# Gate products of a decoder layer divided by tokens between decode, stick-breaking and dilated attention

## The chip, the core and the metric

The kernel runs on one core of one Trainium2 chip. The time is the device time of one execution in microseconds (us); lower is better. One launch computes the whole layer for 1024 prompt tokens and 8 decoding tokens.

## What is computed

Only the part around the change is shown. `z` is one projection of the normalized tokens; its last 2048 columns are the two gates.

```python
u = rmsnorm(x, g_mix)
z = u @ w_in                                   # q/k/v of 12 dilated heads, q/k/v of 8 stick-breaking heads, ga, gb
oa = combine_groups([dilated(q, k, v, win, dil, slopes) for win, dil in ((128, 1), (512, 4), (2048, 16))])
ob = stick_breaking(q, k, v, ...)              # suffix sums of -softplus(z) in place of a softmax
x  = x + (sigmoid(ga) * (oa @ w_oa) + sigmoid(gb) * (ob @ w_ob)) @ w_out
```

After it come the experts (32, two for each token) and a per-layer embedding, which the change does not touch.

## The kernel before

All engines are programmed by hand with semaphores. The program is a row of stages, each a block at whose end the engines meet: norm, `project` (q, k, v of all heads), `decode_and_gates` (attention of the 8 decoding tokens), `stick_and_gates` (prompt, stick-breaking), `dilated` (prompt, dilated heads), `merge`, and then residual, route, experts and finish.

Products of full precision are made of three: weights and tokens are cut into a high and a low part (ScalarE copies into the rounded type, VectorE subtracts), and TensorE multiplies low by high, high by low and high by high. `uh` and `ul` are the parts of all 1032 tokens. A *chunk* is 128 of the 2048 gate columns; there are 16. A *group* is one chunk for 344 tokens (`NS`, a third): 8 blocks of 1024 inputs by three products, `M` = 24 matmuls of 128x344, accumulated in one bank, and then moved out by ScalarE to `gate` and by a DMA to `gT`, which `merge` reads. A chunk has 3 groups, so there are 48 groups. None of them is needed before `merge`; they are there to fill TensorE while other engines work on attention. For each chunk 512 KB of weights are loaded (`gw`) and cut once (`gwh` by ScalarE, `gwl` by VectorE; the function is called `cut` in every stage).

`decode_and_gates` computes chunks 0 to 5, one group in each of its 18 steps. At given steps each engine does a piece of the decoding: `D_SCORES_T` = 6, `D_VALUES` = 8, the scores of the stick-breaking part on VectorE at steps 8 to 11, their transposes at 13, `S_VALUES` = 16, the outputs at 18.

`stick_and_gates` computes chunks 6 to 15. It has 71 steps of a pipeline over 64 units (head pair, block of 128 queries, head). `fills` spreads the 720 gate matmuls: 72 of them (one chunk, `CHUNK`) in the first four steps on top of an even share of about 9 in every step.

`dilated` holds no gate products. It has two head pairs (`PAIRS`) of 16 units each: units 0 to 7 are the blocks of the dense window, 8 to 15 those of the two strided ones, whose queries and keys are read with a stride. A unit goes through four pieces of work at fixed distances in steps. `scores(a)`: TensorE multiplies, VectorE adds the bias and takes the maximum (L1070). At `EXP_LAG` = 18 ScalarE takes the exponential (L1014), at `TURN_LAG` = 19 TensorE transposes (L911) and VectorE and ScalarE copy one head each to `pT` (L1053, L1007), at `VALUE_LAG` = 20 TensorE multiplies by the values (L949), and at `EVICT_LAG` = 21 the result is added up. The second pair's scores start four steps after the last of the first pair. Before the exponentials of a pair can start, the maxima of all its units are sent through memory to be put into another order (`classes_out`, L853 and L855): a wait at step 17 (`at_joint`), and again at step 37. At the very end the sums take the same way (L963) and the result is multiplied by the inverse (L1097). In each step an engine does its pieces in the order in which the code has them, and nothing is reordered. Two banks `O[0]`, `O[1]` take the values by turns, and the operands of both pairs have their own memory and are all loaded at the start.

## Time and profile before

| | us |
|---|---|
| median of 3 runs | 2022.81 (2019.29 to 2024.43) |
| the profiled execution, its own time | 2021.45 |
| its span, first to last instruction | 2019.8 |
| project, start of the first and of the last product | 37.4 and 402.8 |
| decode_and_gates, first gate product to last copy | 416.3 to 513.1 |
| stick_and_gates, first scores to last gate moved out | 514.8 to 806.4 |
| dilated, first load issued to final multiplication | 809.5 to 982.5 |
| merge, first product | 989.5 |

Over the span TensorE is busy 86%, VectorE 59% and ScalarE 48%, and the mean granted clock of TensorE is 0.916 of full speed. A wait in the tables below stands on the row of the instruction that waited, in brackets behind its tile names, with the engine that ended it. The granted clock of a window is 1.00 at 2.4 GHz and 0.50 at 1.2 GHz; values between are means over both.

### The profile page before, as it was taken

The numbers are of one execution on the slowest core, as the hardware profiler recorded it, in microseconds if no ns is written. First come the engines' busy times: TensorE is split into PE (matmuls) and PEld (weight loads), VectorE is DVE, ScalarE is ACT, GpSimd is POOL, SyncE is SP. The second block draws the span as 40 slices with busy tenths as digits, with TensorE's granted clock in tenths as the row PEclk, the third lists the DMA queues.
The fourth block names the chain that finished last, engine by engine and source line by source line (L and its number), as shares of the span: only waits on it lengthen the run. The fifth ranks groups of instructions, "written<-read, shape, count | busy, mean of one in ns | idle before, by whom it ended". The sixth has DMA issues, their size and how long they took to land. (4 is left out here: it accounts for less than half of the span.)

```text
span 2019.8 us, 27422 instructions
## 1 busy us (share of the span) xinstructions
PE 1746.6 (86%) x9832; PEld 1491.5 (74%) x9832; DVE 1197.1 (59%) x1564; ACT 962.2 (48%) x1351; POOL 200.5 (10%) x294
## 2 busy tenths in 40 slices
PE   5999999959888887676597973999999999994898
PEld 4999999948666666354496852788888888873785
DVE  5122221125499997432464236899999999993664
ACT  4112111111476775134442112778787878782454
POOL 0011110030000000000130001311111111111000
PEclk7999999979899999675798985999999999997899
DMA  4344443196351200500345314999999999993420
GB/s 126 116 125 126 126 126 105 53 275 215 100 179 53 74 31 19 193 1 12 105 136 180 125 44 147 386 387 385 384 382 383 389 389 384 388 384 125 175 79 32
DMA packets 151862, 375.80 MB, mean 186 GB/s; under 512 B 21507, under 2 KB 94835, under 8 KB 131300
## 3 DMA queue, kind: packets, MB, share of 16 engines
q1 hardware_dynamic: 116594, 308.16, 42.2%
q0 software_dynamic: 15424, 36.00, 5.7%
q10 hardware_dynamic: 19762, 30.56, 4.4%
q8 instruction: 51, 0.84, 0.2%
q14 instruction: 31, 0.25, 0.0%
HBM read 326.86 MB, written 72.12 MB: 198 GB/s over the span
## 5 line engine op out<-in xcount | busy, mean ns | idle before, releaser
L96 PE MATMUL p_acc<-uh,p_wl 128*128 128x344 f32 x720 | 234.9, 326 | 8.5 <-DVE ul L329 8.5
L98 PE MATMUL p_acc<-uh,p_wh 128*128 128x344 f32 x720 | 231.1, 321 | 0.0
L97 PE MATMUL p_acc<-ul,p_wh 128*128 128x344 f32 x720 | 231.1, 321 | 0.0
L306 ACT ACTIVATE p_zc<-p_acc 128x344 f32<-128x344 f32 x90 | 41.2, 457 | 292.4 <-PE p_acc L98 288.1
L2313 DVE TENSOR_TENSOR x_wgl<-x_wg,x_wgh 128x2048 fp32r<-128x2048 f32 x66 | 148.3, 2287 | 16.2 <-ACT x_wgh L2250 14.8
L2313 DVE TENSOR_TENSOR x_wul<-x_wu,x_wuh 128x2048 fp32r<-128x2048 f32 x66 | 148.3, 2288 | 15.9 <-ACT x_wuh L2250 15.8
L2335 DVE TENSOR_TENSOR x_wdl<-u,x_wdh 128x1024 fp32r<-128x1024 f32 x128 | 148.2, 1219 | 11.2 <-ACT x_wdh L2256 11.2
L96 PEld LDWEIGHTS p_acc<-uh,p_wl 128*128 128x128 f32 x720 | 136.0, 189 | 11.9 <-issue 8.2
L342 DVE COPY p_zk<-p_tp 128x512 f32<-128x512 f32 x40 | 25.8, 686 | 193.8 <-PE p_tp L259 193.8
L97 PEld LDWEIGHTS p_acc<-ul,p_wh 128*128 128x128 f32 x720 | 136.2, 189 | 0.0
L98 PEld LDWEIGHTS p_acc<-uh,p_wh 128*128 128x128 f32 x720 | 136.2, 189 | 0.0
L2256 ACT ACTIVATE x_wdh<-u 128x1024 fp32r<-128x1024 f32 x128 | 124.8, 1058 | 0.0
L2250 ACT ACTIVATE x_wgh<-x_wg 128x2048 fp32r<-128x2048 f32 x64 | 119.0, 1917 | 0.0
L2250 ACT ACTIVATE x_wuh<-x_wu 128x2048 fp32r<-128x2048 f32 x64 | 118.7, 1907 | 0.0
L96 PE MATMUL x_Y<-x_wdh,x_hl 128*128 128x512 f32 x256 | 104.1, 407 | 3.9 <-DVE x_hl L2330 3.9
L96 PE MATMUL x_G<-x_wgh,x_xl 128*128 128x512 f32 x256 | 100.8, 394 | 4.8 <-DVE x_xl L2307 4.8
L96 PE MATMUL x_U<-x_wuh,x_xl 128*128 128x512 f32 x256 | 102.6, 401 | 0.0
L97 PE MATMUL x_Y<-x_wdl,x_hh 128*128 128x512 f32 x256 | 101.0, 395 | 0.0
L98 PE MATMUL x_Y<-x_wdh,x_hh 128*128 128x512 f32 x256 | 100.9, 394 | 0.0
L97 PE MATMUL x_G<-x_wgl,x_xh 128*128 128x512 f32 x256 | 100.5, 393 | 0.0
L98 PE MATMUL x_G<-x_wgh,x_xh 128*128 128x512 f32 x256 | 100.4, 392 | 0.0
L98 PE MATMUL x_U<-x_wuh,x_xh 128*128 128x512 f32 x256 | 100.1, 391 | 0.0
(375 smaller groups left out, 4246.7 us busy)
## 6 DMA issues: line engine op xcount, KB each, us to landing
x_wg<-in_w_gate SPq DMA_DIRECT2D x64, 1024.0 KB, 8.1
x_wu<-in_w_up SPq DMA_DIRECT2D x64, 1024.0 KB, 8.3
u<-in_w_down SPq DMA_DIRECT2D x32, 2048.0 KB, 12.6
zT<-p_zc ACTq DMA_DIRECT2D x30, 516.0 KB, 3.5
p_w<-in_w_in SPq DMA_DIRECT2D x30, 512.0 KB, 5.4
ztok<-p_zk POOLq DMA_DIRECT2D x20, 512.0 KB, 4.7
m_gate<-gT SPq DMA_DIRECT2D x16, 516.0 KB, 4.3
f_y<-ys POOLq DMA_DIRECT2D x16, 512.0 KB, 5.1
```

Of the source, the lines that this page charges most:

```text
L96: pe.matmul(out, w_low, m_high, start=first, stop=False)
L97: pe.matmul(out, w_high, m_low, start=False, stop=False)
L98: return pe.matmul(out, w_high, m_high, start=False, stop=last)
L306: act.activation(zc[:, b, s * NS:(s + 1) * NS], acc[b * NSPLIT + s][:, 0:NS], ACT.Copy).then_inc(zc_full, 1)
L342: dve.tensor_copy(zk[:, b, t0:t0 + m, :], tp[n][:, :, :]).then_inc(zk_full, 1)
L2250: act.activation(wh[:, HALVES[half], :], w[:, HALVES[half], :], ACT.Copy).then_inc(full, 1)
L2256: act.activation(wdh[:, k, :], wd[:, b, k, :], ACT.Copy).then_inc(dh_full, 1)
L2313: dve.tensor_tensor(wl[:, s, :], w[:, s, :], wh[:, s, :], ALU.subtract).then_inc(full, 1)
L2335: dve.tensor_tensor(wdl[:, k, :], wd[:, b, k, :], wdh[:, k, :], ALU.subtract).then_inc(dl_full, 1)
```

## The change

The tokens are divided: `uh`, `ul` hold the first 688 tokens (two groups of a chunk), `uh2`, `ul2` the last 344. `decode_and_gates` now does two groups each of chunks 0 to 7 (16 groups, was 18), `stick_and_gates` two groups each of chunks 8 to 15 (16 groups, was 30), and `dilated` the third group of all 16 chunks. All 16 weight chunks are therefore loaded and cut a second time in `dilated`. The total of matmuls is the same. In `dilated` a table `plan` says how many gate matmuls follow the transposes of each step on TensorE: 24 ahead of the first scores, 6 in each of steps 0 to 15, 24 in steps 16 and 17, 6 in steps 18 to 33, 8 in 34 to 36, 24 in step 37, 3 in steps 38 to 53, and the last 24 after the last values. They have one bank (`gacc`), so a chunk starts when the one before it has been moved out; that bank is taken from `O`, of which one is left. The operands of the two head pairs now share their memory, and those of the second pair are loaded when the first is done with them.

```diff
+EARLY = NSPLIT - 1
...
-DECODE_GATES = 6
+DECODE_GATES = 8
...
+        parts = [(uh, ul, slice(0, EARLY * NS)), (uh2, ul2, slice(EARLY * NS, NT))]
...
-            for k in range(KD):
-                act.activation(uh[:, k, :], u[:, k, :], ACT.Copy).then_inc(uh_full, 1)
+            for high, low, t in parts:
+                for k in range(KD):
+                    act.activation(high[:, k, :], u[:, k, t], ACT.Copy).then_inc(uh_full, 1)
...
-            for k in range(KD):
-                dve.wait_ge(uh_full, k + 1)
-                dve.tensor_tensor(ul[:, k, :], u[:, k, :], uh[:, k, :], ALU.subtract).then_inc(ul_full, 1)
+            for n, (high, low, t) in enumerate(parts):
+                for k in range(KD):
+                    dve.wait_ge(uh_full, n * KD + k + 1)
+                    dve.tensor_tensor(low[:, k, :], u[:, k, t], high[:, k, :], ALU.subtract).then_inc(ul_full, 1)
...
-        CHUNK = M * NSPLIT
+        CHUNK = M * EARLY
...
-        evict_at = [min(done_at((n + 1) * M) + (n >= 8), LAST) for n in range(CH * NSPLIT)]
+        evict_at = [min(done_at((n + 1) * M) + (n >= 8), LAST) for n in range(CH * EARLY)]
...
-        EXP_LAG, TURN_LAG, VALUE_LAG, EVICT_LAG, SUM_LAG, INV_LAG, DONE_LAG = 18, 19, 20, 21, 26, 28, 32
+        EXP_LAG, TURN_LAG, VALUE_LAG, EVICT_LAG, SUM_LAG, INV_LAG, DONE_LAG = 18, 19, 20, 20, 26, 28, 32
...
+        CHUNKS_ = 2 * KD
+        M = KD * 3
+        OPENING = -1
+
+        quarter, whole = [M // 4] * 4, [M]
+        plan = {OPENING: M}
+        at_step = 0
+        for share in [quarter] * 4 + [whole] * 2 + [quarter] * 4 + [[M // 3] * 3, whole, [M // 8] * 8, [M // 8] * 8]:
+            for n in share:
+                plan[at_step] = n
+                at_step += 1
+        plan[score_step(TOTAL - 1) + EVICT_LAG + 1] = M
+        first_m, n_m = {}, 0
+        for n in sorted(plan):
+            first_m[n] = n_m
+            n_m += plan[n]
+        gate_starts = {n: first_m[n] // M for n in plan if first_m[n] % M == 0}
+        gate_ends = {n: first_m[n] // M for n in plan if (first_m[n] + plan[n]) % M == 0}
+        started = sorted(gate_starts)
+        cut_at = {started[c - 1]: c for c in range(1, CHUNKS_)}
+        evict_at = {n + 1: c for n, c in gate_ends.items()}
+
+        q = sb("q", [P, N_DIL, SEQ])
+        k = sb("k", [P, N_DIL, SEQ])
+        v = sb("v", [P, N_DIL, QT, P])
+        gw = sb("gw", [P, 2, KD, P])
+        gwh = sb("gwh", [P, 2, KD, P], F32R)
+        gwl = sb("gwl", [P, 2, KD, P], F32R)
...
-        O = [ps(f"O{n}", [P, 512]) for n in range(2)]
-        nat_ps = O[0][0:ROWS, P:2 * P]
-        inv_ps = O[0][0:ROWS, 2 * P:3 * P]
-        far_ps = O[0][:, 3 * P:3 * P + ROWS].rearrange("p (b i) -> p b i", b=2)
-        sum_ps = O[0][:, 3 * P + ROWS:3 * P + 2 * ROWS].rearrange("p (b i) -> p b i", b=2)
+        O = ps("O", [P, 512])
+        gacc = ps("gacc", [P, 512])
...
                     natural_out(p_)
+                    if p_ == 0:
+                        sp.wait_ge(row_full, 2 * QT)
+                        load_qk(sp, 1, 0)
+                    else:
+                        sp.wait_ge(o_full, QT)
+                        load_v(sp, 1, [0])
                     sp.wait_ge(row_full, 2 * (p_ + 1) * UNITS)
                     classes_out(p_, mst, 1, mrows[:, p_, 1, :], m_out[p_][1], m_in[p_][1])
+                    if p_ == 0:
+                        load_qk(sp, 1, 1)
+                        load_qk(sp, 1, 2)
+                    else:
+                        sp.wait_ge(o_full, UNITS)
+                        load_v(sp, 1, [1, 2])
...
-                if a >= 2:
-                    evicted(a - 2)
-                if a % 2 == 0:
-                    bank_read(at_step)
+                if a >= 1:
+                    evicted(a - 1)
+                bank_read(at_step)
...
+            def gates(s):
+                for m in range(first_m[s], first_m[s] + plan[s]):
+                    c, x = divmod(m, M)
+                    kk, part = divmod(x, 3)
+                    if x == 0:
+                        pe.wait_ge(gwl_full, c + 1)
+                        need(pe, gate_full, c)
+                    last = pe.matmul(gacc[:, 0:NS], (gwl, gwh, gwh)[part][:, c % 2, kk, :], (uh2, ul2, uh2)[part][:, kk, :],
+                                     start=(x == 0), stop=(x == M - 1), skip_group_check=True)
+                    if x == M - 1:
+                        last.then_inc(gacc_full, 1)
+
+            gates(OPENING)
...
+                if s in plan:
+                    gates(s)
...
+            def load_gate(c):
+                need(act, gwl_full, c - 1)
+                act.dma_start(gw[:, c % 2, :, :], win_v[:, :, QKV + c * P:QKV + (c + 1) * P]).then_inc(gw_in[c % 2], 16)
+
+            def cut(c):
+                if c + 1 < CHUNKS_:
+                    load_gate(c + 1)
+                act.wait_ge(gw_in[c % 2], 16 * (c // 2 + 1))
+                need(act, gacc_full, c - 1)
+                act.activation(gwh[:, c % 2, :, :], gw[:, c % 2, :, :], ACT.Copy).then_inc(gwh_full, 1)
+
+            def evict(c):
+                need(act, g_out[c % 2], 16 * (c // 2))
+                act.wait_ge(gacc_full, c + 1)
+                act.activation(gate[:, c % 2, 0:NS], gacc[:, 0:NS], ACT.Copy).then_inc(gate_full, 1)
+                act.wait_ge(gate_full, c + 1)
+                act.dma_start(gT[c, :, EARLY * NS:NT], gate[:, c % 2, 0:NS]).then_inc(g_out[c % 2], 16)
+
+            load_gate(0)
+            cut(0)
             act.wait_ge(qk_in[0][1], 32)
-            load_v(act, 0)
-            for x in range(N_DIL):
-                load_qk(act, 1, x)
-            load_v(act, 1)
+            load_v(act, 0, range(N_DIL))
+            cut(1)
             for s in range(LAST):
+                if s in evict_at:
+                    evict(evict_at[s])
+                if s in cut_at and cut_at[s] > 1:
+                    cut(cut_at[s])
                 if s in at_evict and place(at_evict[s])[1] < QT:
...
+            cut(0)
             dve.wait_ge(kept, 5)
             for h in range(H_G):
                 for x in range(N_DIL):
                     dve.tensor_scalar(bias[:, h, x, :], md[:, x, :], SLOPES[x * H_G + h], None, ALU.mult)\
                         .then_inc(bias_set, 1)
             dve.wait_ge(bias_set, 2 + H_G * N_DIL)
+            cut(1)
 
             for s in range(LAST):
+                if s in cut_at and cut_at[s] > 1:
+                    cut(cut_at[s])
...
+                if s in at_evict and place(at_evict[s])[1] >= QT:
+                    a = at_evict[s]
+                    p_, u = place(a)
+                    dve.wait_ge(o_full, a + 1)
+                    dve.wait_ge(oa_read, (p_ + 1) * QT)
+                    t = acc[:, p_, queries(u)]
+                    dve.tensor_tensor(t, t, O[:, 0:P], ALU.add).then_inc(ob_read, 1)
...
-        STEPS = GROUPS + 2
+        STEPS = max(GROUPS, S_VALUES + 1) + 2
         S_SCORES = {8: (0, 2), 9: (2, 4), 10: (4, 6), 11: (6, 8)}
-        cut_at = {max(0, (c - 1) * NSPLIT): c for c in range(1, chunks)}
+        cut_at = {max(0, (c - 1) * EARLY): c for c in range(1, chunks)}
...
+                elif n in laid:
+                    for half in range(2):
+                        laid[n](half)
...
-        uh = nc.sbuf_tensor("uh", [P, KD, NT], F32R, side="right")
-        g["uh"] = uh.__enter__()
-        ul = nc.sbuf_tensor("ul", [P, KD, NT], F32R, side="right")
-        g["ul"] = ul.__enter__()
+        late = ExitStack()
+        for n in ("uh2", "ul2"):
+            g[n] = late.enter_context(nc.sbuf_tensor(n, [P, KD, NS], F32R, side="right"))
+        early = ExitStack()
+        for n in ("uh", "ul"):
+            g[n] = early.enter_context(nc.sbuf_tensor(n, [P, KD, EARLY * NS], F32R, side="right"))
```

The first place is TensorE in `dilated`, where in each step the values of one unit (`d_O`), the scores of another (`d_S`) and the transposes of a third (`d_tp`) follow each other. Before:

```order
L949 MATMUL d_O<-d_pT,d_v 64x128 [waits d_oa_read,d_pT_full1,d_pT_full0]
L949 MATMUL d_O<-d_pT,d_v 64x128 x3
L898 MATMUL d_S<-d_k,d_q 128x256 [waits d_row_full]
L898 MATMUL d_S<-d_k,d_q 128x256
L911 MATMUL d_tp<-ident,d_row 128x128 [waits d_pT_full0,d_p_full]
L911 MATMUL d_tp<-ident,d_row 128x128
L911 MATMUL d_tp<-ident,d_row 128x128 [waits d_pT_full1,d_p_full]
L911 MATMUL d_tp<-ident,d_row 128x128
```

In the changed kernel the same step, the one at which a gate chunk starts:

```order
L996 MATMUL d_O<-d_pT,d_v 64x128 [waits d_nat_kept,d_oa_read,d_joint_step,d_pT_full1,d_pT_full0]
L996 MATMUL d_O<-d_pT,d_v 64x128 x3
L946 MATMUL d_S<-d_k,d_q 128x256 [waits d_row_full]
L946 MATMUL d_S<-d_k,d_q 128x256
L959 MATMUL d_tp<-ident,d_row 128x128 [waits d_pT_full0,d_p_full]
L959 MATMUL d_tp<-ident,d_row 128x128
L959 MATMUL d_tp<-ident,d_row 128x128 [waits d_pT_full1,d_p_full]
L959 MATMUL d_tp<-ident,d_row 128x128
L1023 MATMUL d_gacc<-uh,d_gwl 128x344 [waits d_gate_full,d_gwl_full]
L1023 MATMUL d_gacc<-ul,d_gwh 128x344
L1023 MATMUL d_gacc<-uh,d_gwh 128x344
```

Gate products now stand between the transposes of a step and the values of the next, and the first of a chunk waits for the last chunk to be moved out and for the cut weights.

The second place is ScalarE in `dilated` at such a step, here with the exponentials of the step before (`d_row`). Before, the copy of the result (`d_acc`) followed them at once:

```order
L1014 ACTIVATE d_row,d_den<-d_row,d_nm 128x256 [waits d_nm_full]
L1014 ACTIVATE d_row,d_den<-d_row,d_nm 128x256
L1001 ACTIVATE d_acc<-d_O 128x128 [waits d_o_full]
L1007 ACTIVATE d_pT<-d_tp 128x256 [waits d_tp_full,d_o_full]
L1014 ACTIVATE d_row,d_den<-d_row,d_nm 128x256 [waits d_nm_full]
```

In the changed kernel:

```order
L1098 ACTIVATE d_row,d_den<-d_row,d_nm 128x256 [waits d_nm_full]
L1098 ACTIVATE d_row,d_den<-d_row,d_nm 128x256
L1067 ACTIVATE u<-d_gacc 128x344 [waits d_gacc_full,d_g_out0]
L1069 DMA gT<-u 128x344 [waits d_gate_full]
L1055 DMA d_gw<-in_w_in 128x8x128 [waits d_gwl_full]
L1062 ACTIVATE d_gwh<-d_gw 128x1024 [waits d_gacc_full,d_gw_in0]
L1085 ACTIVATE d_acc<-d_O 128x128 [waits d_o_full]
L1091 ACTIVATE d_pT<-d_tp 128x256 [waits d_tp_full,d_o_full]
L1098 ACTIVATE d_row,d_den<-d_row,d_nm 128x256 [waits d_nm_full]
```

Four instructions (a chunk moved out, its DMA, the next load, the next cut) stand ahead of the copies of the step.

The third place is VectorE at the start of `dilated`, where the bias tables (`d_bias`) are made ahead of the first maxima (the ISA rows, `d_mst`). Before:

```order
L1028 SCALAR_TENSOR_TENSOR d_row<-d_row 128x256 [waits d_bias_set]
L1033 TENSOR_SCALAR d_bias<-d_row 128x256 [waits d_kept]
L1033 TENSOR_SCALAR d_bias<-d_row 128x256 x11
L1070 ISA d_row,d_mst<-d_bias,d_S 128x128 [waits d_s_full,d_bias_set]
L1070 ISA d_mst 128x1
```

In the changed kernel:

```order
L1119 SCALAR_TENSOR_TENSOR d_row<-d_row 128x256 [waits d_bias_set]
L1107 TENSOR_TENSOR d_gwl<-d_gw,d_gwh 128x1024 [waits d_gwh_full]
L1125 TENSOR_SCALAR d_bias<-d_row 128x256 [waits d_kept]
L1125 TENSOR_SCALAR d_bias<-d_row 128x256 x11
L1107 TENSOR_TENSOR d_gwl<-d_gw,d_gwh 128x1024 [waits d_gwh_full,d_bias_set]
L1107 TENSOR_TENSOR d_gwl<-d_gw,d_gwh 128x1024 [waits d_gwh_full]
L1172 ISA d_row,d_mst<-d_bias,d_S 128x128 [waits d_s_full]
```

Three cuts now stand ahead of the first maximum; each waits for ScalarE, which waits for the load.

## Rows read from the trace of the kernel before

**Rows 1.** Windows of core 0: stretch, its length, busy us (instructions) of each engine, clock, DMA.

```profile
545.00:795.00 250.00, 210.43 (x1564) 164.29 (x1563) 232.50 (x406) 179.72 (x338) 0.00 (x0) 0.98 0.22 72
...
808.00:985.00 177.00, 113.25 (x668) 76.65 (x668) 56.33 (x209) 50.85 (x176) 2.18 (x6) 0.64 0.21 63
...
816.50:836.00 19.50, 17.13 (x91) 11.17 (x89) 14.20 (x66) 0.00 (x0) 0.00 (x0) 0.85 1.08 345
...
921.50:971.00 49.50, 38.36 (x236) 27.46 (x235) 12.06 (x28) 24.55 (x84) 0.00 (x0) 0.55 0.05 12
```

**Rows 2.** Windows again: two short ones in dilated, one of back-to-back products in project.

```profile
860.00:865.00 5.00, 4.42 (x24) 2.48 (x20) 1.10 (x5) 1.84 (x9) 0.00 (x0) 0.50 0.00 0
870.00:875.00 5.00, 3.89 (x32) 2.60 (x28) 1.86 (x9) 2.53 (x11) 0.00 (x0) 1.00 0.00 0
80.00:120.00 40.00, 40.00 (x264) 39.88 (x264) 8.17 (x13) 7.42 (x13) 4.98 (x8) 1.00 0.49 143
```

**Rows 3.** Groups by line, 514 to 808 us: count, busy us, mean ns, idle before.

```profile
L614 ACT ACTIVATE u<-s_g_acc 128x344 f32<-128x344 f32 x30 | 13.2, 442 | 10.4 <-PE s_g_acc L583 10.4
L664 DVE TENSOR_TENSOR s_g_wl<-e_pk,s_g_wh 128x1024 fp32r<-128x1024 f32 x10 | 12.2, 1223 | 22.0 <-ACT s_g_wh L607 21.9
L607 ACT ACTIVATE s_g_wh<-e_pk 128x1024 fp32r<-128x1024 f32 x10 | 10.5, 1051 | 11.3 <-DMA e_pk<-in_w_in 7.6 <-PE s_g_acc L583 3.7
```

**Rows 4.** Timeline at the start of project: start, length, engine, line, tiles.

```profile
36.05 9.23 DVE L329 TENSOR_TENSOR ul<-u,uh 128x1032 fp32r<-128x1032 f32 x8
...
46.11 0.46 ACT L306 ACTIVATE p_zc<-p_acc 128x344 f32<-128x344 f32 x1 [2.66 <-PE p_acc L98]
```

**Rows 5.** Timeline of decode_and_gates; the last row is the next stage's first load.

```profile
429.80 0.37 ACTq L1443 DMA_DIRECT2D gT<-u  x1
...
500.38 1.92 PE L1507 MATMUL o_bank<-c_kq,u 128*32 128x512 f32 x16
...
514.82 0.34 SPq L507 DMA_DIRECT2D e_pk<-zT  x1
```

**Rows 6.** Timeline of VectorE in stick_and_gates, near start and end.

```profile
539.01 1.23 DVE L664 TENSOR_TENSOR s_g_wl<-e_pk,s_g_wh 128x1024 fp32r<-128x1024 f32 x1 [7.43 <-ACT s_g_wh L607]
...
802.25 0.69 DVE L706 COPY s_aT<-s_tp 128x512 f32<-128x512 f32 x1 [1.17 <-PE s_tp L555]
```

**Rows 7.** Timeline of dilated, first scores of the first pair.

```profile
813.99 2.51 DVE L1033 TENSOR_SCALAR d_bias<-d_row 128x256 f32<-128x256 f32 x12 [2.03 <-POOL d_row L884]
...
814.98 1.66 PE L898 MATMUL d_S<-d_k,d_q 64*128 64x128 f32 x8 [9.12 <-DMA d_k<-zT]
...
817.93 2.96 ACTq L838 DMA_DIRECT2D d_v<-ztok  x4
...
835.17 0.68 DVE L1070 CUSTOM_DVE_ANT_0 d_row<-d_bias,d_S 128x512 f32<-128x512 f32 x1
```

**Rows 8.** Timeline of dilated around its three exchanges through memory.

```profile
842.61 0.40 ACT L1014 ACTIVATE d_row<-d_row,d_nm 128x128 f32<-128x128 f32 x1 [36.26 <-DVE d_nm L1047]
...
914.70 0.68 DVE L1070 CUSTOM_DVE_ANT_0 d_row<-d_bias,d_S 128x512 f32<-128x512 f32 x1
...
920.62 0.40 ACT L1014 ACTIVATE d_row<-d_row,d_nm 128x128 f32<-128x128 f32 x1 [11.52 <-DVE d_nm L1047]
...
969.25 1.09 PE L949 MATMUL d_O<-d_pT,d_v 128*64 128x128 f32 x16 [0.80 <-ACT d_pT L1007]
...
973.36 0.25 PE L963 MATMUL d_O<-ident,d_drows 16*128 16x16 f32 x1 [3.01 <-DMA d_drows<-maxes]
```

**Rows 9.** Timeline of dilated: values of three steps, a copy, wide strided scores.

```profile
863.17 1.12 PE L949 MATMUL d_O<-d_pT,d_v 128*64 128x128 f32 x8 [0.58 <-DVE d_pT L1053]
...
867.08 0.66 PE L949 MATMUL d_O<-d_pT,d_v 128*64 128x128 f32 x8 [0.58 <-DVE d_pT L1053]
...
869.05 0.38 ACT L1007 ACTIVATE d_pT<-d_tp 128x256 f32<-128x256 f32 x1 [0.94 <-PE d_tp L911]
...
869.53 0.66 PE L949 MATMUL d_O<-d_pT,d_v 128*64 128x128 f32 x8 [0.58 <-DVE d_pT L1053]
...
898.04 2.20 PE L898 MATMUL d_S<-d_k,d_q 64*128 64x256 f32 x8
```

87 lines of the change are left out of this document (47 added, 40 removed).

## Prediction

> **What bounds the kernel now.** I read the windows by stage first, because the change moves work between stages with different limits. In the middle of stick-breaking VectorE is busy 232.5 of 250 us while TensorE is busy 210 at a clock of 0.98 [rows 1]. The reader is to see that the gate products there already lie beside VectorE: taking them out frees an engine that does not set the pace. In dilated no engine is full: TensorE is busy 113 of 177 us at a mean clock of 0.64, VectorE 56, ScalarE 51 [rows 1]. That stage is a chain from engine to engine, so I read its timeline by steps. Two windows inside it differ only in the clock: 0.50 with TensorE busy 4.42 of 5 us, and 1.00 with 3.89 of 5 [rows 2]. A step takes 3.91 us (863.17 to 867.08) in the first state and 2.45 us (867.08 to 869.53) in the second [rows 9]. So the hope of the change is the clock in dilated, and its costs are what its cuts put into the chain. Project runs products back to back: 264 in 40 us, 0.152 us each [rows 2]. A group of 24 is 3.64 us at full clock and about 7.3 at half.
>
> **Project.** The first group waits for the low parts of the tokens, 8 subtractions of 1032 columns in 9.23 us (1.15 each), and ends at 46.1 [rows 4]. Now the first eight have 688 columns, 0.79 us each by length with the fixed part kept. At half clock three products take 0.9 us, so TensorE becomes the slower of the two: about 0.9 for a block. Eight blocks save some 2.5 us. The second eight (0.44 each) run under the second group. I take -2.5, between 0 and -3.
>
> **Decode.** Two groups fewer are 7.3 us of TensorE work; the values of stick-breaking, now bare, start at 500.4 and the next stage at 514.8 [rows 5]. But cuts come at steps 0, 2, 4 up to 12 instead of 0, 3, 6 up to 12: two more cuts of 1.22 us on VectorE, of which each waits for ScalarE's 1.05 [rows 3]. Two of them now stand ahead of the softmax and among the scores for which step 13 waits, and TensorE has nothing else to do at that wait. Each can cost cut and wait, 2.3 us. Ends: -7.3 and +1; 7.3 minus two such delays is 2.7, and one more load in a stretch that fills the DMA engines costs a little. I take -2.
>
> **Stick-breaking.** It loses 14 groups, 51 us of TensorE work at full clock, and two cuts. Three things are on the path. At the start VectorE waits 7.43 us ahead of the third cut [rows 6]; the even and the early share give 27 gate matmuls for each of the first steps, now 17; over the three steps ahead of that cut these are 31 fewer (4.7 us), and part overlaps other waits: -3. In the middle two cuts of 1.22 with their waits (22.0 us over ten, nearly all at the start) [rows 3], and VectorE's idle time, 17.5 of 250 us [rows 1]. Much of that idle time is the small gaps between instructions; I take -6 for both. At the end TensorE's turn and gate shares stand ahead of the last copies at 802.25, whose waits on TensorE are of that size [rows 6]; some 4.5 matmuls fewer in each of five steps are -3. Sum -12; ends -4 (two cuts with waits) and -24 (all idle time and the start).
>
> **Dilated, start.** Before, scores start at 814.98, when their operands have landed, and the bias tables are ready at 816.5 [rows 7]. Now 24 gate products stand ahead of the scores, and they need a load, a cut of 1.05 and one of 1.22 [rows 3]. If the load lands with the scores' operands at about 815.5, they start at 817.8, and from half clock rising on the way take about 6.5: scores start at 824.3, +9.3.
>
> **Dilated, first pair's scores.** They end at 835.9 [rows 7]. TensorE is busy 17.1 of 19.5 us there [rows 1], and receives four chunks, 14.6 us: some 2.4 are absorbed. The third cut, ahead of the first maximum, needs a load issued only behind five loads of values (2.96 us for four [rows 7]): 3 us. The other three stop the maxima for a chunk's moving out, two issues and the cuts (0.44, 0.37 twice, 1.05, 1.22 [rows 3, 5]); since TensorE can be two units ahead, 1 us is left of each on average. 14.6 - 2.4 + 3 + 3 = 18, of which I take 16.5 for the better clock. Ends +10 and +22.
>
> **First exchange.** 835.9 to 842.6, 6.7 us [rows 7, 8]. Behind the last scores now stand 6 + 48 gate products (8.2 us) with two waits of 0.7 for the one bank, then on ScalarE the moving out, issues and a cut (2.2) before the first exponential: 12 less the 1.4 us of the last maximum, 10.6. +3.8.
>
> **First pair's values beside the second's scores.** 842.6 to 915.4, 72.8 us [rows 8]. At full clock: two steps, 2.5. Eight short steps: the 0.91 us of six products against an idle gap of 0.58 [rows 9] gives 2.45 to 2.78, I take 2.64. Four with narrow strided scores, 3.3. Three long ones with wide strided scores, which take 2.2 [rows 9] and which I put at 1.95, 4.9 each, and a last of 4.4. That is 56. At each step that starts a chunk, ScalarE has 0.94 us of idle time ahead of its copy [rows 9] and receives 0.44 + 0.74 + 1.05 = 2.2; VectorE's cut follows with 1.22 before its own copy, and behind both stand the values of the next step. So 2.4 us, three times, and 1.5 where the step is long: 8.7. Sum 64.6, **-8**. At half clock throughout, each step would take 4.9 (1.0 + 1.1 + 1.0 + 1.8) and the stretch 98, +25.
>
> **Second exchange, second pair, end.** 915.4 to 920.6 [rows 8]: 8 + 24 products, a bank wait and again moving out and cut ahead of the exponentials, +2.7. The second pair's values run 49.5 us at 0.55 [rows 1]. Three products fit into the gap; one cut adds 2.4; more time at full clock gives back as much: 0, ends -5 and +6. At the end 24 products (3.64, or 7.3 at half clock) start when the last values end at 970.3, and the sums arrive at 973.36 [rows 8]: +0.7 to +4.3, I take +2.
>
> **Sum.** Dilated 9.3 + 16.5 + 3.8 - 8 + 2.7 + 0 + 2 = +26.3. With -2.5 - 2 - 12 it is +9.8 on the profiled execution's 2021.45, whose time lies 1.4 below the median of 2022.81: **2031 us**. Chance 0.5, its own range 2018 to 2043.
>
> **A rule against the row.** The windows show 0.50 for over 15 us while TensorE is busy 4.42 of 5 us [rows 2]; being busy alone did not raise the clock there. The Trainium skill ("TensorE: Matmul & The Clock Gate", Part 1) says that the engine is throttled by default and that sustained activity releases it. By that rule the fuller queue brings full clock and the sum stays 2031; by the row taken alone the stretch costs 25 us more. I side with full clock, for a reason of this trace: in stick-breaking the same mixture of gate products, transposes and values holds 0.98 with TensorE busy 84% [rows 1].
>
> **Rivals.** (1) Faster: the cuts in dilated are hidden. ScalarE is idle in two thirds of the stage [rows 1]; if a chunk is moved out and cut while it would wait anyway, 8.7, 3, 2.4 and about 3.4 us at the exchanges fall away, 17.5 together: 2014. It decides at whether ScalarE's 2.2 us fit between the exponentials of one step and the copy of the next; 0.94 us is there. Chance 0.2. (2) The clock stays at half in dilated as in its row: 2056. Chance 0.12. (3) The change does not do what it is made for: VectorE in stick-breaking is so full that only two cuts go, -4 instead of -12, perhaps with a clock that falls where gate products are thinner: 2040. Chance 0.1. The rest, 0.08, lies on the fast side: the decode gives its whole 7.3, and the first pair's scores cost only +10, 2019 and below.
>
> **Numbers.** 0.3%, 6 us, is about what a measurement of this kernel tells from no change. Slower: 0.26 of the first case (it is a little skewed to its upper side, and 2029 to 2043 is over half), 0.22 of the second and third rival: 0.48. Same: 0.2 of the first and 0.02 of the others: 0.22. Faster: 0.04, 0.18 and 0.08: 0.30. The range leaves out the ends of rivals 1 and 2: 2008 to 2050.
>
> **What would show it.** In the profile after: scores in dilated start some 15 us after the stage's first load (before 5.5); VectorE's waits on ScalarE ahead of its cuts in dilated sum to over 15 us; the granted clock of the stage is above 0.85; the stage is about 26 us longer; stick-breaking is about 12 shorter, with VectorE still over 90% busy in its middle. The prediction is wrong if the steps with a cut are no longer than the others, if the clock stays near 0.64, or if stick-breaking shortens by 20 us.

## The result, and the profile after

The changed kernel takes 2043.34 us (median of 5, 2037.23 to 2046.51), the kernel before 2023.77 in the same session (2019.29 to 2028.41). The ratio is 1.0089, 95% interval 1.0063 to 1.0116: about 18 us slower. The profiled execution took 2046.51 us. The forecast was 2031, range 2008 to 2050. One execution of e5_half took 6252 us and is left out of its figures below.

The windows of the changed kernel (columns as in [rows 1]): the middle of stick-breaking, dilated, its first scores, the first exchange, the values beside the second pair's scores, and the second pair's values.

```profile
538.00:785.00 247.00, 186.02 (x1271) 136.06 (x1271) 228.61 (x399) 169.54 (x315) 0.00 (x0) 0.88 0.18 56
...
796.00:1004.00 208.00, 162.13 (x1052) 124.62 (x1052) 75.47 (x225) 75.19 (x208) 2.19 (x6) 0.89 0.37 106
...
820.00:860.00 40.00, 37.94 (x184) 27.17 (x185) 17.41 (x68) 5.81 (x8) 0.00 (x0) 0.92 0.29 84
860.00:875.00 15.00, 7.65 (x46) 6.83 (x44) 3.04 (x6) 3.47 (x6) 0.00 (x0) 0.87 0.85 269
...
880.00:941.00 61.00, 55.83 (x422) 42.70 (x421) 27.82 (x92) 29.11 (x86) 0.00 (x0) 0.99 0.20 56
...
950.00:992.00 42.00, 36.10 (x284) 26.98 (x285) 14.45 (x30) 26.97 (x89) 0.00 (x0) 0.88 0.17 39
```

Two things meet the eye against [rows 1]. The clock in dilated went from 0.64 to 0.89, which is what the change could hope for. And the same filling now is thin in stick-breaking, where the clock fell from 0.98 to 0.88 while VectorE is as busy as before.

ScalarE's timeline shows where dilated pays: at its start, and between the last maximum of the first pair and the first exponential (L1098; before, [rows 8]).

```profile
796.38 1.07 ACTq L1055 DMA_DIRECT2D d_gw<-in_w_in  x2
805.39 1.06 ACT L1062 ACTIVATE d_gwh<-d_gw 128x1024 fp32r<-128x1024 f32 x1 [12.51 <-DMA d_gw<-in_w_in]
806.51 0.37 ACTq L870 DMA_DIRECT2D d_v<-ztok  x1
806.92 4.56 ACTq L874 DMA_DIRECT2D d_v<-ztok  x4
811.52 0.82 ACTq L1055 DMA_DIRECT2D d_gw<-in_w_in  x1
812.39 1.06 ACT L1062 ACTIVATE d_gwh<-d_gw 128x1024 fp32r<-128x1024 f32 x1 [5.95 <-issue]
...
817.65 1.06 ACT L1062 ACTIVATE d_gwh<-d_gw 128x1024 fp32r<-128x1024 f32 x1 [2.98 <-DMA d_gw<-in_w_in]
...
863.33 0.45 ACTq L1055 DMA_DIRECT2D d_gw<-in_w_in  x1
...
868.00 0.45 ACTq L1055 DMA_DIRECT2D d_gw<-in_w_in  x1
873.76 1.06 ACT L1062 ACTIVATE d_gwh<-d_gw 128x1024 fp32r<-128x1024 f32 x1 [6.19 <-DMA d_gw<-in_w_in]
874.72 0.39 ACT L1098 ACTIVATE d_row<-d_row,d_nm 128x128 f32<-128x128 f32 x1
```

These rows show three cuts (L1062) ahead of the first maximum, of which the first waits for a load that lies among the loads of q and k, and one cut ahead of the first exponential, whose load was issued at 863.33 and is waited for until 873.76. The exponentials' own input had long been ready: VectorE's last step of the exchange (L1142) was over at 867.6.

```profile
867.42 0.18 DVE L1142 TENSOR_SCALAR d_nm<-d_oth 128x32 f32<-128x32 f32 x1
874.85 1.23 DVE L1107 TENSOR_TENSOR d_gwl<-d_gw,d_gwh 128x1024 fp32r<-128x1024 f32 x1 [7.25 <-ACT d_gwh L1062]
```

To compare kernels I divide dilated at the same eight events in every trace: first load issued, first maximum, last maximum of the first pair, first exponential, last maximum of the second pair, its first exponential, last values, merge's first product. All lengths are differences of times in the timelines, in us.

```
kernel               start | scores 1 | exch. 1 | values 1 + scores 2 | exch. 2 | values 2 | end  | dilated
before                 7.1 |   19.3   |   6.8   |        72.8         |   5.2   |   49.7   | 19.2 | 180.1
changed               23.6 |   37.9   |  16.9   |        65.9         |   8.7   |   42.3   | 19.6 | 214.8
e1_none                7.1 |   19.6   |   5.4   |        69.7         |   5.3   |   51.4   | 19.0 | 177.5
e2_two_cuts           17.8 |   36.6   |  10.2   |        58.5         |   7.1   |   40.6   | 19.4 | 190.3
e3_few_products       23.5 |   28.3   |  10.0   |        72.5         |   9.0   |   53.2   | 18.6 | 215.0
e4_late_plan           7.1 |   23.5   |  14.3   |        77.6         |   8.6   |   43.8   | 19.5 | 194.4
e5_half                7.1 |   24.0   |  14.6   |        66.1         |   6.1   |   41.4   | 19.2 | 178.3
e6_loads_later        23.3 |   37.9   |  11.7   |        63.9         |   8.6   |   40.0   | 19.9 | 205.3
e7_cuts_behind        18.1 |   38.0   |   9.8   |        74.9         |   7.4   |   44.1   | 19.8 | 212.1
e9_only_cuts_behind   18.1 |   37.9   |  10.2   |        62.2         |   7.5   |   43.1   | 19.6 | 198.7
e11_all_mended         7.1 |   19.3   |   6.0   |        77.2         |   8.3   |   44.2   | 19.5 | 181.8
e8_half_mended         7.1 |   20.1   |   6.0   |        60.7         |   6.1   |   40.7   | 19.5 | 160.1
```

Ahead of dilated the changed kernel is 13.1 us earlier (its first load at 796.4, before 809.5), dilated itself is 34.7 longer, and what lies behind merge's first product is 1030.2 us in the kernel before and 1033.7 in the changed one (1030.3 to 1033.4 in the others, which have the same code there). These three add up to the 25 us between the two profiled executions. The changed kernel's earlier stages are on the slow side: over the nine kernels that have them unchanged, dilated starts at 793.5 to 797.0, mean 794.9.

### The profile page after: what moved, and what is told of

Its sections match the earlier page's. It is cut to its first block and busy times, and to the rows that moved or that the text cites. A ratio compares the mean times of both kernels' runs of the same rounds, so it can differ in the third digit from the quotient of the medians.

```text
span 2044.9 us, 27555 instructions
## 1 busy us (share of the span) xinstructions
PE 1760.4 (86%) x9832; PEld 1500.5 (73%) x9832; DVE 1218.9 (60%) x1588; ACT 981.9 (48%) x1375; POOL 187.2 (9%) x294
## 5 line engine op out<-in xcount | busy, mean ns | idle before, releaser
L2411 DVE TENSOR_TENSOR x_wul<-x_wu,x_wuh 128x2048 fp32r<-128x2048 f32 x66 | 148.3, 2289 | 16.5 <-ACT x_wuh L2348 16.5
```

Source lines behind the costliest of these rows:

```text
L2411: dve.tensor_tensor(wl[:, s, :], w[:, s, :], wh[:, s, :], ALU.subtract).then_inc(full, 1)
```

## The experiments

Theory: dilated pays for the 16 chunks by where their cuts, loads and first products stand, not by the products' number alone. Rivals: it is the products (TensorE's time), or the single bank and the shared operand memory, or the earlier stages never won anything.

### e1_none, e2_two_cuts, e3_few_products: what the parts cost

```diff
# e1_none
-        CHUNKS_ = 2 * KD
+        CHUNKS_ = 0
+        plan = {}
# e2_two_cuts: cut() and its load run for chunks 0 and 1 only, in load_gate, scalar and vector
-                        pe.wait_ge(gwl_full, c + 1)
+                        pe.wait_ge(gwl_full, min(c, 1) + 1)
# e3_few_products
+                    if 1 < x < M - 1:
+                        continue
```

> Leaves out the last third of all 16 gate chunks (no loads, cuts or products of gates in dilated attention; their third of the result is filled with whatever the buffer holds, by the same 16 stores, issued at the start). It keeps what the change does elsewhere: 8 chunks each in decode and stick-breaking, one bank for the values, shared operand memory. My theory: the earlier stages give about 13 us, and the 35 us that dilated is longer are all paid for its gate work; then dilated is back at about 180 us from first load to merge's first product, its clock at about 0.64, and the time is about 2009 (2004 to 2014). Rival A: the single bank and the shared operand memory are a part of the 35 us; then it is 2016 or more, with dilated over 186. Rival B: the gates' third costs less than 20 us; 2023 or more.

Measured: 2003.92, ratio 0.9896 (0.9868 to 0.9924), just below the expected range; dilated 177.5. The single bank and shared memory cost nothing (rival A out), and the earlier stages are worth some 15 us. So the last third costs dilated 37.3 us (214.8 against 177.5).

> In dilated the weights of the first two chunks are used for all 16 (other numbers result): 14 loads of 512 KB, 14 copies and 14 subtractions are gone, all products stay. My theory: the third cut ahead of the first maximum gives 3 us, stalls in the first pair's scores 4 to 6, the load waited for ahead of the first exponentials and its cuts 7 to 8, three cut steps 6, second exchange and one cut step 4: 24 to 27 together, about 2018 (2012 to 2024). Rival: TensorE's time for the products is what sets those stretches and the cuts are mostly hidden beside it; then no more than 10 us come back, 2033 or more.

Measured: 2017.53, ratio 0.9978 (0.9965 to 0.9991), as expected in total. By the table the 14 loads and cuts cost 5.8 at the start, 1.3 in the first scores, 6.7 in the first exchange, 7.4 and 1.6 and 1.7 behind: 24.5. The first scores came out otherwise than I had expected: beside the products the cuts there are hidden, and it is the products that cost 17.3 (36.6 against 19.3). The windows say why, and what the products give in the values:

```profile
812.00:849.00 37.00, 36.31 (x191) 25.76 (x189) 14.65 (x66) 1.84 (x5) 0.00 (x0) 1.00 0.15 50
858.90:917.40 58.50, 57.93 (x443) 44.38 (x442) 23.88 (x89) 27.75 (x92) 0.00 (x0) 1.00 0.11 36
924.50:965.10 40.60, 34.92 (x285) 25.64 (x284) 12.25 (x27) 26.70 (x90) 0.00 (x0) 0.92 0.15 39
```

In the first row TensorE is busy 36.3 of 37 us at full clock, so the products have no idle time of TensorE left to lie in. In the second, with 112 matmuls more than e1_none (443 against 331), the stretch is 11.2 us *shorter* (58.5 against 69.7), and the clock is 1.00 in place of 0.64. e1_none has there:

```profile
826.30:896.00 69.70, 57.36 (x331) 37.61 (x331) 23.91 (x89) 26.31 (x88) 0.00 (x0) 0.64 0.10 36
901.30:952.70 51.40, 38.66 (x236) 27.61 (x236) 12.29 (x27) 26.31 (x88) 0.00 (x0) 0.55 0.11 29
```

> In dilated 3 of the 24 products of each chunk are done (other numbers result); all loads, cuts, moves out and stores stay. My theory: start -6, first pair's scores -12, exchanges -4, end -3, but the granted clock in the values' stretches falls back to about 0.55 to 0.65 and gives back some 10 of the 14 us won there; sum about 2028 (2020 to 2036). Rival A: the products are nearly the whole cost, the cuts hidden: 2015 or less. Rival B: the cuts and loads are the whole cost: 2040 or more, since the clock's gain is lost too.

Measured: 2042.14, ratio 1.0099 (1.0080 to 1.0118): not the 2020 to 2036 that I expected, but rival B. Of 384 products 336 are gone and nothing is won: the clock is back at 0.69 and 0.55 in the two values' stretches, which are 6.6 and 10.9 us longer, and that takes what the first scores and exchange gain (9.6 and 6.9). The windows of the two stretches:

```profile
855.70:928.10 72.40, 57.42 (x348) 38.51 (x347) 29.16 (x94) 31.75 (x97) 0.00 (x0) 0.69 0.25 75
937.10:990.30 53.20, 40.16 (x243) 28.84 (x241) 14.56 (x29) 27.88 (x91) 0.00 (x0) 0.55 0.13 34
```

The parts don't add up to one price. Loads, cuts and moving out with nearly no products lengthen dilated by 37.5 us (215.0 against 177.5), but taken away from beside the products the loads and cuts give back 24.5.

### e4_late_plan, e6_loads_later: where the work stands

```diff
# e4_late_plan
-        plan = {OPENING: M}
+        plan = {16: M, 17: M}
+        plan.update({n: M // 2 for n in range(18, 34)})
+        plan.update({34: M // 3, 35: M // 3, 36: M // 3, 37: M})
+        plan.update({n: M // 4 for n in range(38, 54)})
# e6_loads_later, on the changed kernel, sync queue
                     if p_ == 0:
+                        sp.wait_ge(o_full, 2)
                         load_qk(sp, 1, 1)
```

> Same work as the changed kernel, another plan: no gate products before step 16; 24 in steps 16 and 17, 12 in steps 18 to 33, 8 in 34 to 36, 24 in 37, 6 in 38 to 53. The first load follows the values' loads, the first two cuts on VectorE stand at steps 10 and 14. My theory: start and first pair's scores go back to near before (-30 to -35); the values beside the second's scores take twice the products and four more cuts, +20 to +24, the second pair's values +11, the end -4: about 2035 (2028 to 2042). Rival: the values' stretches have free TensorE time at full clock, so that more products cost little there; 2022 or less.

Measured: 2022.24, ratio 1.0001 (0.9986 to 1.0016): not the 2028 to 2042 that I expected, but about the rival's number. Start and first scores gave 30.9 back as expected. The values beside the scores with twice the products are 11.7 longer, not 20 to 24, and the second pair's values 1.5, not 11. That is the rival's reason: at a clock of 1.00 the second pair's values had room for the products, and the first pair's had some.

> The changed kernel, but the loads of the second pair's strided queries and keys (four of 512 KB) wait until two units' values are done, so that they don't lie beside the exchange and the ninth gate load. My theory: that load took some 10 us because it shares the DMA engines with them, and ScalarE waits 6.2 us for it ahead of the first exponential; now first exchange 10 to 11 in place of 16.9, the rest unchanged: 2037 (2034 to 2040). Rival: the wait is the load's own length from its late issue (863.3), as long without neighbours: no difference, 2043.

Measured: 2036.29, ratio 1.0065 (1.0045 to 1.0084), as expected; the exchange is 11.7, a little above the 10 to 11 expected. The page of DMA issues for 860 to 875 us shows the load alone against the load beside four others, first the changed kernel, then this one (KB each, median us from issue to landing):

```profile
d_q<-zT SPq DMA_DIRECT2D x2, 512.0 KB, 5.9
d_k<-zT SPq DMA_DIRECT2D x2, 512.0 KB, 7.6
d_gw<-in_w_in ACTq DMA_DIRECT2D x2, 512.0 KB, 10.4
```

```profile
d_gw<-in_w_in ACTq DMA_DIRECT2D x2, 512.0 KB, 4.4
```

### e7_cuts_behind, e9_only_cuts_behind: the place of a cut in a step

```diff
# e7_cuts_behind, ScalarE; VectorE's cut likewise behind its copies and maxima
-                if s in evict_at:
-                    evict(evict_at[s])
-                if s in cut_at and cut_at[s] > 1:
-                    cut(cut_at[s])
                 if s in at_evict and place(at_evict[s])[1] < QT:
...
                                        accum_out=one(den, p_, b, u)).then_inc(p_full, 1)
+                if s in evict_at:
+                    evict(evict_at[s])
+                if s in cut_at and cut_at[s] > 1:
+                    cut(cut_at[s])
# e9_only_cuts_behind: evict() stays where it was
```

> The changed kernel with a chunk's moving out and cut behind the exponentials of the step on ScalarE and behind the copies and maxima on VectorE, in place of ahead of them. My theory: the cuts cost because they stand ahead of the copies on which the next values hang; behind them they lie in ScalarE's idle time: the 7.4 us of the values beside the second's scores and the 1.7 of the second pair's largely go (-6), first exchange -5 since the first exponential no longer stands behind the ninth cut, first pair's scores unchanged: about 2032 (2027 to 2037). Rival: ScalarE and the next chunk's products only wait elsewhere, a cut costs the same wherever it stands: 2040 or more.

> The changed kernel with only the cut behind the exponentials, copies and maxima; the chunk's moving out stays ahead of the step's copies. If the 9 us that the run with both behind lost beside the second's scores came from TensorE waiting for the bank (the next chunk's first product stands ahead of the next values), they come back and the cut steps cost less than in the changed kernel: first maximum 0 to 1 us behind the first scores (5.8), first exchange 10 (16.9), values beside the second's scores 62 to 65 (65.9; 74.9 with both behind); 2026 to 2030. Rival: it is the late cut itself that costs; then that stretch stays over 70 and the time at 2036 or more.

Measured: e7 2040.64 (1.0099, 1.0076 to 1.0123), e9 2026.47 (1.0030, 1.0014 to 1.0047). Both free the first maximum (start 18.1, from 23.6) and the first exponential (9.8 and 10.2, from 16.9). With both behind, the values beside the scores take 74.9, with the moving out ahead 62.2. So e7 missed its range and came out at its rival's number (2040 or more), and e9, within its range, shows that the rival's reason doesn't hold: a cut doesn't cost the same wherever it stands. ScalarE in e7 at a step that starts a chunk:

```profile
872.03 0.50 ACT L1094 ACTIVATE d_row<-d_row,d_nm 128x256 f32<-128x256 f32 x1
872.43 0.19 ACT L1094 ACTIVATION_READ_ACCUMULATOR d_row<-d_row,d_nm 128x1 f32 x1
872.52 0.44 ACT L1067 ACTIVATE u<-d_gacc 128x344 f32<-128x344 f32 x1
...
873.94 1.06 ACT L1062 ACTIVATE d_gwh<-d_gw 128x1024 fp32r<-128x1024 f32 x1 [0.98 <-ACT u L1067]
875.41 0.28 ACT L1081 ACTIVATE d_acc<-d_O 128x128 f32<-128x128 f32 x1 [0.41 <-PE d_O L996]
877.66 0.39 ACT L1087 ACTIVATE d_pT<-d_tp 128x256 f32<-128x256 f32 x1 [1.97 <-PE d_tp L959]
```

and TensorE, whose next chunk waits 1.95 us for the moving out (L1067), with the values (L996) behind it in its queue:

```profile
873.11 0.40 PE L1023 MATMUL d_gacc<-uh,d_gwl 128*128 128x344 f32 x1 [1.95 <-ACT u L1067]
...
874.25 1.12 PE L996 MATMUL d_O<-d_pT,d_v 128*64 128x128 f32 x8
```

Over the stretch these waits are five and 9.3 us, and the mean clock is 0.91 in place of e9's 0.97. So the moving out is urgent, because a full bank blocks the queue; the cut is not, because its result is needed steps later. In the changed kernel both stood ahead of the copies:

```profile
883.62 0.39 ACT L1091 ACTIVATE d_pT<-d_tp 128x256 f32<-128x256 f32 x1 [0.99 <-PE d_tp L959]
...
887.43 0.38 ACT L1091 ACTIVATE d_pT<-d_tp 128x256 f32<-128x256 f32 x1
...
890.98 0.39 ACT L1091 ACTIVATE d_pT<-d_tp 128x256 f32<-128x256 f32 x1 [0.99 <-PE d_tp L959]
```

From the first copy to the third are 7.36 us, two steps of 2.75 and 1.9 more. Laid beside e2_two_cuts value by value, the 7.4 us that the changed kernel's stretch is longer are 1.9, 1.9, 0.8 and 0.4 at its four chunk starts, 4.9 in all, and 2.5 ahead of them. Those 2.5 are a late cost of the load waited for in the exchange: TensorE did nothing while it was awaited, and its first steps behind it ran at a clock of 0.50.

```profile
870.00:874.70 4.70, 0.00 (x0) 0.00 (x0) 0.00 (x0) 0.94 (x1) 0.00 (x0) 0.61 0.91 273
874.70:880.00 5.30, 4.75 (x21) 3.62 (x21) 1.58 (x3) 2.42 (x11) 0.00 (x0) 0.50 0.01 2
```

In e2 the clock there is 1.00, and in e6, whose load is not late, the first two values come as early as in e2. In e9 the four chunk starts cost 1.2 us together; its other 2.5 lie ahead of the second value, where TensorE waits once for a late cut (1.6 us).

### e10_stick_twice: what sets the middle of stick-breaking

```diff
# each gate product of stick_and_gates twice
+                    for n in range(2):
+                        last = pe.matmul(acc[grp % 2][:, 0:NS], lhs[:, c % 2, kk, :], rhs[:, kk, t],
+                                         start=(x == 0 and n == 0), stop=(x == M - 1 and n == 1),
```

> The changed kernel, but stick-breaking does each of its 384 gate products twice (sums twice as large result), so that TensorE has the filling of 32 groups there and still only 8 cuts. In the changed kernel the middle of the stage (third cut to last scores) is as long as before, 240.5 and 239.9 us, although two cuts and their waits are gone; VectorE waits more for TensorE's transposes (6.4 us, before 2.1) and the clock is 0.88 (before 0.98). If the thinner filling and its clock took back the gain, the middle falls to 235 to 237 with the clock near 0.98, and the whole time by no more than 3, since start and end of the stage get their products back (+5). Rival: VectorE alone sets the middle, and two cuts were worth nothing there; then it stays at 239 to 242 whatever the clock, and the whole time rises by 4 to 8.

Measured: 2046.10, ratio 1.0114 (1.0086 to 1.0141). The windows of the middle, third cut to last scores, of this kernel and of e9_only_cuts_behind, which has the changed kernel's code in this stage:

```profile
530.40:768.70 238.30, 207.16 (x1519) 161.45 (x1517) 221.19 (x385) 166.00 (x308) 0.00 (x0) 0.98 0.21 66
```

```profile
530.10:765.50 235.40, 179.45 (x1221) 129.36 (x1221) 222.59 (x389) 165.97 (x308) 0.00 (x0) 0.90 0.22 67
```

My idea that the fallen clock took back the gain is not borne out: with the clock at 0.98 the middle takes 239.5 (529.2 to 768.7), in the rival's 239 to 242. Over eight kernels with the changed kernel's stick-breaking (changed, e1 to e4, e6, e7, e9) it is 236.6 to 241.7, mean 238.8, at about 0.9; before, it was 241.1. This run alone would not tell whether the doubled products took what the clock gave. But e5_half and e8_half_mended, with 24 groups and the clock at 0.94 and 0.93, have 241.0 and 242.8. VectorE is busy 92 to 95% of the middle in all of these, and the length does not follow what TensorE does, so I take VectorE to set it. What two cuts less are worth is not shown: the kernels with 8 cuts scatter from 236.6 to 242.8 around the 241.1 of the one trace with 10. Start and end of the stage got their products back as expected (24.8 and 25.6 us, in the changed kernel 20.8 and 22.4). The whole rose by 3 us by the medians and by 5 by the ratios, about the lower end of the rival's 4 to 8; the scores of this run's stage began 2.7 us earlier (504.4 against 507.1) with the same code ahead of them.

### e5_half, e8_half_mended, e11_all_mended: how much to divide

```diff
# e5_half: stick_and_gates does chunks 8 to 15 whole (24 groups), dilated the third of 8 chunks
-        CHUNKS_ = 2 * KD
+        CHUNKS_ = KD
+        plan = {16: M, 17: M}
+        plan.update({n: M // 4 for n in range(18, 34)})
+        plan[37] = M
+        plan.update({n: M // 8 for n in range(38, 46)})
# e8_half_mended: with e6's wait, e9's order, the first two subtractions at steps 13 and 15, and
+        plan = {16: M, 17: M // 2, 18: M // 2}
+        plan.update({n: M // 4 for n in range(19, 35)})
# e11_all_mended: the same mends with 16 chunks
+        plan.update({n: M // 2 for n in range(19, 37)})
+        plan[37] = M
+        plan.update({n: M // 4 for n in range(38, 54)})
```

> Only chunks 0 to 7 are divided by tokens; stick-breaking does chunks 8 to 15 whole (24 groups, changed kernel 16, before 30), and dilated the last third of 8 chunks: 24 products in steps 16, 17 and 37, 6 in 18 to 33, 3 in 38 to 45; its first load follows the values' loads. My theory: start and first pair's scores as before plus some 2 us (27 from first load to the last maximum), first exchange 9 to 12, values beside the second's scores 66, second exchange 8, second pair's values 43, end 19: dilated 173, 7 less than before; earlier stages 9 to 13 less than before. Sum 2001 to 2006. Rival A: stick-breaking gives nothing with 24 groups, so only decode and project are won (7 us): 2008 to 2011. Rival B: the clock falls in the second pair's values, where only 3 products stand for 8 steps: +6.

Measured: 2010.61, ratio 0.9943 (0.9920 to 0.9965). Faster than before, though not by what was expected. It is rival A's number (2008 to 2011), but not for its reason: the earlier stages gave 9.7, within the 9 to 13 expected, and it is dilated that takes 178.3 in place of 173, mainly since the first scores had two cuts in them (24.0) and the exchange the same late load (14.6). Stick-breaking with 24 groups takes 288.1 from first scores to last gate product (290.2 in e8_half_mended), 285.0 with 16 and 290.6 with 30.

> As the version in which 8 chunks are divided, with four edits in dilated: the second pair's strided loads wait for two units' values; the cut (not the moving out) stands behind the exponentials on ScalarE and behind copies and maxima on VectorE; the first two subtractions stand at steps 13 and 15 in place of 10 and 14; steps 17 and 18 have 12 products each in place of 24 in step 17, and the quarters run from 19 to 34. Expected: first pair's scores 21 to 22 (24.0), first exchange 8 (14.6), values beside the second's scores 64 (66.1), the rest the same: dilated 8 to 11 us shorter, 2002 to 2005. Rival: a cut behind the exponentials delays the next step's copies by as much: 2006 to 2009, with the exchange as the only gain.

Measured: **1995.13, ratio 0.9882 (0.9859 to 0.9905)**, the best of all, better than the 2002 to 2005 expected. Against e5_half: first scores -3.9, first exchange -8.6, values beside scores -5.4. Its windows of the last two:

```profile
826.30:832.30 6.00, 5.36 (x33) 4.87 (x32) 1.61 (x5) 1.55 (x3) 0.00 (x0) 1.00 0.38 98
832.30:893.00 60.70, 58.69 (x447) 44.89 (x446) 29.45 (x94) 32.83 (x98) 0.00 (x0) 1.00 0.31 100
```

The exchange that was idle (by the windows before, TensorE was busy 0.26 of its 6.6 us) holds 33 matmuls and is no longer than before. I had put 2 us more on it.

> The changed kernel's division (all 16 chunks, 8 each in decode and stick-breaking) with the placement in dilated that the mended half version has: nothing ahead of the first scores, 24 products in step 16, 12 in each of 17 to 36, 24 in 37, 6 in 38 to 53; strided loads later, cuts behind, first two subtractions at steps 13 and 15. Against the mended half version (1995, dilated 160.1 us) it has four more chunks beside the second's scores, where TensorE is already nearly full, and three more in the second pair's values. My theory: TensorE sets the first stretch, so it is longer by the products' 14 to 16 us, the second by 2 to 3, stick-breaking is 4 to 5 shorter: 2006 to 2012, dilated 176 to 180. Rival: at full clock the values' stretches still have room, and whole division is worth as much as half: 1994 to 2000.

Measured: 2011.99, ratio 0.9954 (0.9937 to 0.9971), as expected, except that dilated is 181.8. It has the changed kernel's division, with the same loads, cuts and products, and its dilated is 33.0 us shorter (181.8 against 214.8): that is what their places cost. So the change's own division can be faster than before; half of it is better by 17 us. The largest part (16.5) lies in the values beside the scores, where TensorE is full, and the second exchange and the second pair's values add 5.7; stick-breaking with whole chunks costs the half version some of it back (290 us, here 282).

## Why the prediction came out on the right side, point by point

The forecast was slower by 8; measured were 18 to 20 (25 between the two profiled executions). The sign held, and so did the mechanism: in dilated a full clock against cuts that stand in the chain. The size did not; it is more than twice the forecast. The terms, in its own words and order:

- **Project -2.5:** -4.0 (last product 402.8, now 398.8), beyond its end of -3; 0.4 of it lie ahead of the first product (37.4, now 37.0). **Decode -2:** the next stage's first scores came 7.8 earlier, so decode gave 3.8, within its ends.
- **Stick-breaking -12:** -5.6 (290.6 to 285.0). This term failed in one part. The start's -3 is -3.3 (first scores to third cut 24.1, now 20.8) and the end's -3 is -3.0 (25.4, now 22.4); over the eight kernels with this stage they are -2.6 and -1.6, so that the end's agreement is partly luck. "I take -6 for both", cuts and idle time in the middle, was +0.6 in this pair and -2.3 in the mean of eight. Of VectorE's 18.2 us of idle time there (529 to 769 us), 7.9 are gaps ahead of one of its own instructions (L698) at which it waits for nothing, as the text itself had feared, and its waits for TensorE's transposes grew from 2.1 to 6.4; none of it came free. The third rival (-4) named this, with a fallen clock as a possible cause; e10 speaks against the clock.
- **Dilated, start +9.3, and the third cut's 3:** first load to first maximum +16.5; the scores themselves start 17.8 us after the stage's first load, before 5.5, so 12.2 later and not 9.3. Without the third cut (e2) the first maximum is at +10.7, so the third cut, taken at 3, costs 5.8: its load came behind four loads of values, whose issue now took 4.56 us (2.96 in [rows 7]).
- **First pair's scores, 14.6 - 2.4 + 3:** +18.6, of which the products are 17.3 and the cuts 1.3, where 12.2 and 3 were taken. Six products in a step were priced at 0.91; with the change of operands they take 1.14 (846.62 to 847.75), 3.7 more over 16 steps; that the change is the cause was not tried. And the discount "for the better clock" was not there: the clock was at 0.85 before [rows 1], and the strided scores don't follow it (last section).
- **First exchange +3.8:** +10.1. The step that failed is "issues and a cut (2.2)": it priced the cut's ScalarE time and left out its load. The load shares the DMA engines with the second pair's strided q and k, which the change also moved there. e6 gives 5.2 of it back.
- **Values beside scores -8:** -6.9. The four loads and cuts cost 7.4, where 8.7 were taken, but only 4.9 of it at the steps that were priced (1.9, 1.9, 0.8, 0.4); 2.5 are the half clock behind the exchange's late load, which the forecast had no term for. So the agreement in this term is partly luck; an ordinary step is 2.75, taken 2.64. The sum of 56 has a slip: it counts the first two steps as 2.5 together. At 2.5 each its own terms give 58.4, and e2, without those cuts, took 58.5.
- **Second exchange +2.7:** +3.5. **Second pair's values 0:** -7.4, beyond its end of -5. The clock went from 0.55 to 0.88 with three products in a step; e1 against e2 shows 10.8 for the products alone. The better clock was worth more than "gives back as much". **End +2:** +0.4.

Sum in dilated +34.7 against +26.3, ahead of it -13.1 against -16.5. Too little was charged to the first exchange (6.3), the first pair's start and scores (9.3) and too much hoped of stick-breaking (6.4); the second pair's values paid 7.4 of it back, project and decode 3.3. With the 3.5 us behind merge's first product, for which the forecast had no term, these are the 15 us between +9.8 and the 25 of the profiled executions. So the forecast was kept within its range by luck as well, since a part of its errors cancelled. The measured median lies at the upper edge of the first case's own 2018 to 2043, and the third rival's number, 2040, is nearer, though its cause accounts for 6.4 us only.

Of the signs it named, the late scores (17.8 us after the first load, "some 15"), VectorE's waits on ScalarE ahead of its cuts in dilated (58.5 us, "over 15"), the clock (0.89) and VectorE's share in stick-breaking (0.93) came true; dilated 26 longer (34.7) and stick-breaking 12 shorter (5.6) did not.

Rival 1, hidden cuts at 2014, is refuted for the order of the changed kernel, and its mechanism is shown to exist for another: put behind the exponentials the loads and cuts cost 62.2 - 58.5 = 3.7 in the values beside the scores in place of 7.4 (e9 against e2), and only 1.2 of it lie at the chunk starts, in place of 4.9. Rival 2, a clock that stays at half, is refuted (0.99 in 880 to 941 us). On the clock the rows side with the Trainium skill ("TensorE: Matmul & The Clock Gate", Part 1), that activity releases a throttle: e1_none and e2_two_cuts differ there by products, and the granted clock is 0.64 and 1.00.

## What to carry to other kernels

A filler is three things, and each wants its own place: its products go where TensorE has room or its clock is low, not where it is already busy; its bank must be emptied ahead of whatever its queue holds next; its cut and its load may wait, and belong behind the chain and away from other loads. Moving filler from a stage to another wins only what the first stage's bounding engine did for it: 14 groups less in stick-breaking were worth 6 us, since VectorE, busy 93% of its middle, set its pace. And dividing work by tokens doubles the cuts; the amount divided is a size to be tuned, and half was best here of the two tried.

## What I had not expected of the hardware

- **The strided score products don't follow the clock.** Eight of 64x256 with a stride take 2.20 us at 898.04 in the kernel before, where the granted clock is 0.50, and 2.20 at 844.50 in the changed one, at 1.00. The narrow ones, 64x128, take 1.31 at a clock of 0.50 and 1.30 at 1.00. Four of 64x256 with whole rows take 1.23 at 0.50 and 0.70 at 1.00. The kernel before, whole rows and then narrow strided ones:

```profile
864.23 1.23 PE L898 MATMUL d_S<-d_k,d_q 64*128 64x256 f32 x4
...
870.12 0.70 PE L898 MATMUL d_S<-d_k,d_q 64*128 64x256 f32 x4
...
875.64 1.30 PE L898 MATMUL d_S<-d_k,d_q 64*128 64x128 f32 x8
...
884.95 1.31 PE L898 MATMUL d_S<-d_k,d_q 64*128 64x128 f32 x8
```

and its windows at these four, in the same order:

```profile
864.20:865.40 1.20, 1.20 (x7) 0.53 (x5) 0.00 (x0) 0.01 (x1) 0.00 (x0) 0.50 0.00 0
870.10:870.80 0.70, 0.70 (x7) 0.35 (x5) 0.01 (x2) 0.47 (x3) 0.00 (x0) 1.00 0.00 0
875.60:876.90 1.30, 1.30 (x11) 1.05 (x9) 0.00 (x0) 0.32 (x2) 0.00 (x0) 1.00 0.00 0
884.90:886.20 1.30, 1.30 (x11) 1.04 (x9) 0.00 (x0) 0.00 (x0) 0.00 (x0) 0.50 0.00 0
```

For the wide strided ones, the window of the kernel before, then timeline and window of the changed one:

```profile
898.00:900.30 2.30, 2.30 (x11) 1.32 (x10) 0.00 (x0) 0.00 (x0) 0.00 (x0) 0.50 0.00 0
```

```profile
844.50 2.20 PE L946 MATMUL d_S<-d_k,d_q 64*128 64x256 f32 x8
```

```profile
844.50:857.00 12.50, 12.50 (x55) 8.06 (x55) 5.55 (x14) 1.52 (x2) 0.00 (x0) 1.00 0.38 132
```

This fits the Trainium skill ("SBUF — State Buffer", Door 1), that accesses which each cross to a new 16-byte line pay a penalty: the stride here is four floats, 16 bytes. That the line is the cause was not tried.

- **More work made a stretch shorter.** 112 products in a chain of small steps took it from 69.7 to 58.5 us (e1 against e2), with the clock at 1.00 in place of 0.64.
- **A load of 512 KB lands after 4.4 us with no other load beside it and after 10.4 beside four others of its size** from the other queue (e6), which were issued within two us of it.
